# Late up-units of an expert layer: where ScalarE rounds the weights and applies Gelu

**Profile.** The page is one execution under the profiler, slowest core; times in us unless marked ns, Lnnn a source line. Parts: engine busy times, 40 slices in busy tenths (PEclk is TensorE's granted clock), DMA queues, the critical chain, the costliest instruction groups (busy, mean ns, idle before and its releaser), DMA issues.

```text
span 1871.7 us, 29600 instructions
## 1 busy us (share of the span) xinstructions
PE 1820.6 (97%) x11935; PEld 1637.6 (87%) x11935; DVE 1264.5 (68%) x2143; ACT 950.8 (51%) x1326; POOL 318.8 (17%) x119
## 2 busy tenths in 40 slices
PE   7999999999999999999999999999999999989998
PEld 7999899999888888888888888888888889878887
DVE  5567875999677777655555557887577445757744
ACT  6457635544455444544444446667555343546533
POOL 0000002670556666500000000030000000100000
PEclk9999999999999999999999999998999999999999
DMA  6444355454444443465555553322155457625543
GB/s 237 161 161 159 134 181 203 161 185 174 158 156 141 152 153 141 158 219 196 194 189 200 185 197 141 136 91 69 55 183 190 166 200 221 177 108 207 186 168 147
DMA packets 44755, 310.60 MB, mean 166 GB/s; under 512 B 5182, under 2 KB 5694, under 8 KB 8160
## 3 DMA queue, kind: packets, MB, share of 16 engines
q1 hardware_dynamic: 42592, 303.58, 44.9%
q0 software_dynamic: 1472, 4.86, 1.5%
q10 hardware_dynamic: 576, 0.55, 0.1%
HBM read 306.84 MB, written 2.13 MB: 165 GB/s over the span
## 4 chain that ended last, share of the span: by engine, by line
PE 59%; DVE 14%; POOL 5%; ACT 4%; issue 1%; ACTq 0%; DVEq 0%
PE bank L1738 18%; PE bank L3105 9%; PE bank L347 7%; PE bank L377 6%; POOL s_ring_lo L1886 5%; PE bank L381 3%; ACT s_w_hi L304 3%; PE bank L364 3%; PE bank L360 2%; PE bank L3364 2%; DVE s_arena L1898 1%; DVE s_ring_lo L310 1%; PE bank L465 1%; DVE s_hT L2012 1%; PE bank L2730 1%
## 5 line engine op out<-in xcount | busy, mean ns | idle before, releaser
L304 ACT ACTIVATE s_w_hi<-s_ring 128x2048 fp32r<-128x2048 f32 x244 | 465.9, 1909 | 132.2 <-PE bank L347 41.8
L310 DVE TENSOR_TENSOR s_ring_lo<-s_ring,s_w_hi 128x2048 fp32r<-128x2048 f32 x183 | 418.8, 2289 | 140.7 <-ACT s_w_hi L304 136.1
L1886 POOL TENSOR_TENSOR s_ring_lo<-s_ring,s_w_hi 128x2048 fp32r<-128x2048 f32 x62 | 286.0, 4613 | 497.9 <-ACT s_w_hi L304 495.0
L1738 PE MATMUL bank<-s_w_hi,s_h_r 128*128 128x512 f32 x1008 | 239.0, 390 | 1.4 <-issue 1.3
L1738 PEld LDWEIGHTS bank<-s_w_hi,s_h_r 128*128 128x128 f32 x1008 | 189.2, 188 | 41.0 <-issue 2.0
L347 PE MATMUL bank<-s_h_r,s_w_hi 128*128 128x256 f32 x1664 | 218.7, 285 | 0.3 <-DVE s_arena L3593 0.3
L347 PEld LDWEIGHTS bank<-s_h_r,s_w_hi 128*128 128x128 f32 x1664 | 207.1, 192 | 4.8 <-issue 3.6
L360 PE MATMUL bank<-s_h_r,s_w_hi 128*128 128x512 f32 x704 | 180.3, 398 | 0.0
L360 PEld LDWEIGHTS bank<-s_h_r,s_w_hi 128*128 128x128 f32 x704 | 126.3, 189 | 22.5
L1843 ACT ACTIVATE s_h_r<-s_arena 128x512 fp32r (+1 forms) x64 | 40.4, 632 | 183.4 <-PE bank L1738 183.3
L3077 DVE TENSOR_TENSOR s_ring_lo<-s_ring,s_spare_r 128x2048 fp32r<-128x2048 f32 x32 | 73.2, 2291 | 77.3 <-ACT s_spare_r L3063 77.3
(11 more groups left out here) (471 smaller groups left out, 2828.9 us busy)
## 6 DMA issues: line engine op xcount, KB each, us to landing
s_ring<-weights SPq DMA_DIRECT2D x282, 1024.0 KB, 4.8
s_arena<-bias_by_distance POOLq DMA_DIRECT2D x12, 384.0 KB, 8.2
s_arena<-mem SPq DMA_DIRECT2D x1, 1024.0 KB, 6.0
s_x<-x SPq DMA_DIRECT2D x1, 1024.0 KB, 13.6
x_away<-s_x SPq DMA_DIRECT2D x1, 1024.0 KB, 9.8
s_arena<-sub_keys SPq DMA_DIRECT2D x1, 1024.0 KB, 11.7
s_arena<-x_away SPq DMA_DIRECT2D x1, 1024.0 KB, 6.9
out<-s_x SPq DMA_DIRECT2D x2, 512.0 KB, 2.6
```

Of the source, the lines that this page charges most:

```text
L304: act.activation(k.w_hi[:, u % 2, :], k.ring[:, u % RING, :], ACT.Copy).then_inc(k.hi_ready, 1)
L310: dve.tensor_tensor(k.ring_lo[:, u % RING, :], k.ring[:, u % RING, :], plain(k.w_hi[:, u % 2, :]), ALU.subtract).then_inc(k.lo_ready, 1)
L1738: last = pe.matmul(ps[4 + 2 * tt + dh][:, :], g[:, b, tt * P:(tt + 1) * P], w[:, b, dh * 512:(dh + 1) * 512], start=(d == 0 and n == 0 and ...
L1886: pool.tensor_tensor(k.ring_lo[:, u % RING, :], k.ring[:, u % RING, :], plain(k.w_hi[:, u % 2, :]), ALU.subtract).then_inc(k.lo_ready, 1)
```

**Old kernel.**

| | before |
|---|---|
| profiled execution, its own time | 1873.53 us |
| span of the profile | 1871.7 us |
| TensorE busy in the stretch 500 to 750 us (five windows of 50 us) | 49.82, 49.71, 49.75, 49.61, 49.69 us |
| VectorE busy in the same windows | 35.52, 34.88, 36.60, 35.85, 37.44 us |
| ScalarE busy in the same windows | 25.43, 24.46, 25.15, 23.48, 24.45 us |
| GpSimd busy in the same windows | 30.26, 34.23, 30.79, 33.72, 31.11 us |
| granted TensorE clock in these windows, share of full speed | 1.00 |
| Gelu of the late up-units (44 instructions), first and last start | 480.7 and 786.3 us |

**Computes.**

```python
def expert_chunk(args):
    hx, ix, gx = args
    u = u_tab[ix]
    act = jax.nn.gelu(jnp.einsum('chkd,cd->chk', u, hx).astype(jnp.float32))
    vv = v_tab[ix]
    return jnp.einsum('chk,chkd->cd', (gx * act).astype(vv.dtype), vv)
```

**Change tried.** In the loop over groups ScalarE no longer rounds the unit after the current one at the head of a step. It rounds the unit after that, between the copy of the group before and the second cross copy of the current unit; the slot that it writes is the one that the current unit has read. Gelu of a unit stands at the end of the unit's own step, behind its second cross copy, and no longer in the next unit's step. Nothing on the other engines is changed.

```diff
         for g in range(GROUPS + 1):
             j = up_at.get(g)
-            if j is not None:
-                if j > EARLY_R:
-                    split_hi(k, act, split_unit(j + 1))
-                    gelu(j - 1)
-                if g < GROUPS:
-                    cross(j, 0)
+            if j is not None and g < GROUPS:
+                cross(j, 0)
             if g >= 1:
                 copy(g - 1)
             if g == GROUPS:
...
                 round_up(0, slice(0, 2))
                 cross(j, 0)
             if j is not None:
+                if j < PAIRS - 1:
+                    split_hi(k, act, split_unit(j + 2))
                 cross(j, 1)
-        gelu(PAIRS - 1)
+                gelu(j)
         act.activation(seam.spare, k.ident[:, 0:1], ACT.Sqrt)
```

**Predicted.** The prediction took a closed chain of VectorE and ScalarE with a serial rounding as the new bound: about 14.55 us per pair against 14.21, 7 us over 21 pairs, less a little at the end, giving 1882 us, range 1870 to 1892.

**Outcome.** About level: a run takes 0.28% more time than it did.

The changed kernel takes 1879.63 us (median of 14 runs, 1876.39 to 1883.46), the kernel before 1875.12 us (14 runs, 1872.04 to 1878.97). The ratio is 1.0028 with a 95% interval of [1.0019, 1.0036]: slower by 0.28%, which is 4.5 us between the medians and 5.3 us by the ratio. The mean clock granted to TensorE is not behind it: at the same 0.990 of full speed seven runs of the changed kernel took 1877.5 to 1880.3 us, and seven runs of the kernel before 1873.4 to 1876.0 us.

What follows compares the result with a forecast made beforehand.

Steps and rivals of the forecast that it cites:

- GpSimd's low half: Late up-units: TensorE's low pass waits 0.51 us per pair for GpSimd; removing it saves at most 11 us over some 21 pairs.
- the new chain: Late up-units, VectorE and ScalarE: with the rounding serial, 6.20 us per unit plus 2.33 per pair, 14.73 us, estimated 14.55.
- the 0.34 us added per pair: Late up-units: the bound goes from 14.21 to about 14.55 us per pair, 7 us over 21 pairs.
- The end of the stage: End of the up-units: the first down-unit's rounding starts earlier, which takes a little off the 7 us; no size given.
- The other side: Late up-units: hand-overs overlap more, chain under 13.9 us, GpSimd wait saved, about 1867 us; faster by over 0.2% given 0.22.
- Bank 0: Late up-units: TensorE would wait for bank 0, since the first half sum comes behind VectorE's multiply; no separate size.

**Why the prediction was right.**

**What bounded before.** The prediction said that TensorE waits once per pair of units for GpSimd's low half, because the rounding on ScalarE starts late, and that the change removes this wait. It does: in the stretch 500 to 750 us the wait of 8.8 us in 17 waits is gone. With Gelu alone moved to its own step and the rounding left in its old place, the wait is there as before (8.6 us, 17 times) and the time is that of the kernel before (ratio 1.0004, interval 0.9994 to 1.0013).

**What bounds after.** The main cause of the loss is the place of the rounding ahead of the second cross copy. VectorE cannot pass the join, which needs that cross copy, and ScalarE cannot round before the copy, which needs VectorE's multiply. So a rounding of 1.91 us is serial in every unit: multiply, copy, rounding, cross copy, join, one-hot build, combine, and the next multiply. One turn of two units and three groups takes 14.39 us in the middle of the stage, against 14.21 us before. Over 19 turns the mean is 14.47 against 14.22 us, which adds 4.7 us; 0.5 us come back at the end of the stage. The stage grew by 4.1 us, from 310.3 to 314.4 us, the whole kernel from 1875.12 to 1879.63 us. The proof is the swap of two calls: with the rounding directly behind the second cross copy, and all else as in the changed kernel, the kernel took 1868.79 us, 0.36% less than before (interval 0.23 to 0.49%), a pair took 13.87 us, and the chain of waits held matmuls of TensorE alone. With the rounding alone moved ahead of the cross copy and Gelu left in its old place, it took 1877.73 us, slower than before by 0.19% (interval 0.09 to 0.28%), with the stage at 314.4 us again.

The Trainium skill, page "PSUM — Partial Sum Buffer", section "Engine vs sequencer instructions", says that the queues of ScalarE and VectorE are strictly first in, first out. The trace agrees: in the changed kernel the rounding starts at 607.28, and the small cross copy behind it only at 609.09, though the matmuls whose sum it copies had ended at 606.29 (a modelled end). Meanwhile VectorE stands idle for 2.14 us ahead of the join that needs the copy.

**What was off in size.** The prediction summed the new chain to 14.73 us from rows of the kernel before, took off a little for overlap and estimated 14.55; in the middle of the stage it measured 14.39 us, so the 0.34 us added per pair were 0.18 there. The forecast took one turn for all. In fact the added time grew from nothing early in the stage (14.18 us a turn in the changed kernel, 14.19 before) to 0.54 us late (14.78 and 14.24), 0.25 in the mean. Two links make up nearly all of the growth from 14.18 to 14.65 us, the turn that ends at 715.21: from the multiply in the group without a unit to the next build 0.48 us instead of 0.25, since the multiply widens from group to group, and from multiply to rounding 0.96 us instead of 0.77 in one unit of the pair. The 1882 us came out at 1879.63. Term by term for the middle turn, from start to start:

| link | rows before, us | changed kernel, us |
|---|---|---|
| build to multiply in the group without a unit | 1.88 | 1.87 |
| that multiply to the next build | 0.45 | 0.37 |
| build and combine to multiply, twice | 2 x 2.81 | 2 x 2.72 |
| multiply to rounding, twice | 2 x 0.73 | 0.75 + 0.85 |
| rounding to cross copy, twice | 2 x 1.91 | 1.81 + 1.82 |
| cross copy to the next build, twice | 2 x 0.75 | 0.74 + 0.74 |
| sum | 14.73 | 14.39 |

The sum took the rounding and one multiply by their durations, which are longer here than the distance to the next start: the rounding takes 1.91 us, and the cross copy starts 1.81 us after it. That is 0.27 us of the 0.34 us between the sums. Build and combine came out 0.09 us shorter each time: in the rows before, the combine started at 609.11, just behind the end of Gelu at 609.08, while in the changed kernel Gelu (609.96 to 610.54) was done long before the combine at 611.70. One link came out longer: one rounding of the pair started 0.34 us after the copy's start instead of 0.24. It also waits for the unit's last low pass, which ended at 613.31, and the matmuls of that unit had begun after an idle of 0.31 us, when the join freed bank 0.

**The end of the stage** was to give a little back, since the first down-unit's rounding starts earlier. From the start of the last low pass's last weight load to the first down-unit it was 785.0 - 783.3 = 1.7 us before and 788.7 - 787.5 = 1.2 us after: 0.5 us. The rounding started 0.55 us ahead of the last unit's first high pass instead of 0.23 us behind it. The trace puts GpSimd and VectorE in between, though no run tests that link: the first down-unit starts 0.07 us behind VectorE's subtraction for it, and that ended 0.54 us behind GpSimd's last subtraction in both kernels (784.93 and 784.39 us before, 788.62 and 788.08 after).

**Gelu** was said to cost nothing in its own step, since it runs under the one-hot build. That held: ScalarE waits 0.5 us for the join ahead of each Gelu, 22.0 us over the 44 units, and the kernel with Gelu alone moved shows no difference.

**The other side** was named as a chain that closes under 13.9 us, with the wait for GpSimd simply saved, at about 1867 us. The chain of the changed kernel did not close so early, but the price was right: where the rounding was taken out of the chain (put behind the second cross copy), TensorE alone needed 13.87 us per pair and the kernel 1868.79 us.

**Bank 0** was named as the place where TensorE would wait, and it does. It is not the cause: with the first join moved ahead of the multiply, which frees bank 0 earlier, a pair took 14.56 us and the kernel 1880.57 us; and with the rounding behind the second cross copy, but the join still behind the multiply, TensorE's wait was gone. It is a link, though, that the forecast left out: a unit that TensorE starts late ends late, and the next rounding waits for it, 0.10 us at 613.40 and 0.20 us at 715.21 (0.96 us from multiply to rounding, against 0.76 in the other unit).

**What to carry to other kernels.**

A long instruction that is moved ahead of a short one, on an engine that runs in program order, delays the short one (here by 1.81 us of a rounding of 1.91): before moving it, look at who waits for the next small instruction, and put the long one behind whatever closes a chain. When one wait is to be removed, write down the second-longest closed chain link by link, from start to start; here it lay 0 to 0.54 us above the bound that was removed. Write it for an early and a late turn, since links can grow along a stage. A swap of two calls on ScalarE turned a loss of 0.28% into a gain of 0.36%.

**What the runs showed that was not expected.**

The weight loads' wait of 0.51 us for GpSimd was worth only 14.21 - 13.87 = 0.34 us of a pair: the rest was hidden, since the matmuls of the high pass ahead of it ran on until 608.78 (a modelled end), 0.08 us before the low pass began. From the high to the low pass it was 2.17 us (606.69 to 608.86) with the wait and 1.93 us (600.21 to 602.14) without it, and the next high pass came another 0.11 us later. And busy matmul time hides the difference almost wholly. The same window, 600 to 650 us, of the kernel before, and then with the rounding behind the cross copy (columns as above):

```profile
600.00:650.00 50.00, 49.75 (x312) 43.90 (x311) 36.60 (x95) 25.15 (x40) 30.79 (x7) 1.00 0.40 148
```

```profile
600.00:650.00 50.00, 50.00 (x316) 44.96 (x315) 36.96 (x95) 25.35 (x40) 33.37 (x8) 1.00 0.41 148
```

PE busy rose by 0.25 us in 50, 0.5%, while a pair became 2.4% shorter; weight loads (PEld) rose by 1.06 us, 2.4%. Over 500 to 750 us it is 0.6% and 3.0%. The Trainium skill, page "Perfetto Trace Analysis", section "Identifying the Most-Contended Engine", says that matmul busy time is a poor measure of how near TensorE is to its limit and that weight-load busy time is a better one. This trace agrees as to the rise; but where TensorE alone set the time, weight loads were busy 44.96 of 50 us, so their share too stays under 100% at the limit.
